# Two projection rounds of a hybrid attention layer computed chunk by chunk together, in eight accumulation banks, with every engine's order written out as a list

## The chip, the cores and the metric

The kernel runs on all 8 cores of one Trainium2 chip. Each core computes 64 of the 512 query rows and does all of the key and value work itself; nothing is exchanged. The metric is the device time of the slowest core in microseconds (us), the median over runs.

## What is computed

One layer on x (512 x 1024) and a memory (256 x 1024). Cut to what the change touches:

```python
h = rms_norm(x, g_in)                # x / sqrt(mean(x*x) + eps) * g
u = h @ w_in                         # one input projection, split by columns:
(q_a, k_a, v_a, q_idx, k_idx, w_idx, z_a, c_q, c_kv, k_rope, z_b, q_m, z_m) = split(u)
y_a = dsa_attention(...)             # indexer scores -> top 128 keys -> attention with ALiBi
y_b = mla_attention(...)             # keys and values from rms_norm(c_kv) @ w_ukv, keys normalised
y_m = memory_attention(...)          # against rms_norm(mem) @ w_mk, w_mv
x + concat(y_a*silu(z_a), y_b*silu(z_b), y_m*silu(z_m)) @ w_out
```

The norms of rows are put on after the matmuls: the kernel multiplies x by the gain alone, and needs the sum over channels of x*x (x_acc) to scale what comes out. Matmuls are made of two-part numbers: every operand is split into a high part (rounded to the matmul's type, made by ScalarE) and a low part (the rest, made by VectorE), and a product takes three matmuls, hi*hi, hi*lo and lo*hi. For a core's own 64 rows both parts stand side by side in one stationary tile, so two matmuls do.

## The kernel before, in words

The weights come in six rounds of eight chunks; a chunk is 128 rows of the contraction. Round 0 (KEY_LATENT, 224 columns) makes the latent c_kv and the rotary and indexer keys (kr); round 1 (KEYS_A, 1160 columns) makes q_idx, w_idx with c_q (wc), and the keys ka of four key tiles; round 2 (VALUES_A, 1024 columns) q_a, q_m and the values va; round 3 the gates, 4 the memory keys and values, 5 the output. "Rounds 1 and 2" of the change's title are these first two, numbers 0 and 1 here. A bank of PSUM holds each accumulation: c_kv bank 2, kr bank 3, q_idx bank 7, wc bank 2, ka banks 3 to 6. Banks 0 and 1 take all short products in turn, and bank 2 the transposes of the attention.

Before, c_kv and wc share bank 2 and kr and the first ka share bank 3, so round 1 can't begin until round 0 has been finished and its banks copied out.

For each chunk SyncE issues the DMA into one of 6 raw slots, ScalarE makes w_hi in one of 4 slots, VectorE makes w_lo over the raw data, TensorE multiplies. A slot is free when TensorE has used the chunk. For each chunk of x (xT_raw) ScalarE makes hT_hi and VectorE hT_lo; the eight squares are made half by ScalarE and half by GpSimd, and GpSimd adds them up into x_acc. When x_acc is complete TensorE sums it over partitions (x_sum, L1246), GpSimd takes the root (rx, L570) and from it the latent's factor cr (L604). With cr, four products b_kv (each two banks, L1278 to L1280) are copied out scaled as kn and vb; GpSimd squares kn (kn_sq), VectorE sums the squares by head, GpSimd takes their roots, VectorE scales (k_nat), TensorE transposes (b_T). The same goes for ka.

Engines run their own instructions strictly in the order written, and wait for each other by semaphores. The order is a table PLACES: each step has its place in the list of each of five engines. All the projection matmuls fill the places on TensorE that the table leaves open, chunk by chunk, each chunk in two parts.

## Time and profile before

| | us |
|---|---|
| median of 3 runs | 162.12 |
| lowest and highest | 161.65, 162.14 |
| span of the profiled core (slowest of 8) | 159.3 |
| spans of the 8 cores | 155.6 to 159.3 |
| TensorE (PE) busy | 139.3 (87%) |
| VectorE (DVE) busy | 132.3 (83%) |
| ScalarE (ACT) busy | 97.6 (61%) |
| GpSimd (POOL) busy | 61.6 (39%) |
| moved by DMA | 27.42 MB, mean 172 GB/s |

The profile follows one execution, on its slowest core, number 4; that execution's own time is not listed beside its span, so what lies around the span is taken as the difference to the median, 2.8 us. Busy time of PE counts a matmul from its start to its modelled end; since the next one starts earlier, the step from start to start is what a matmul costs in a dense row. PEclk is the granted clock of TensorE: 1.00 is 2.4 GHz, 0.50 is 1.2 GHz, and a value between them is a mean over a stretch that has both. The profile's times of DMA landing are from issue to the last byte.

### The profile page before, as it was taken

Reading aid. Unit: us, or ns where it says so; the run is one execution under the profiler, and the core shown is the slowest. Engines: PE = TensorE matmul, PEld = TensorE weight load, DVE = VectorE, ACT = ScalarE, POOL = GpSimd, SP = SyncE. Lnnn points to the kernel's source line nnn. Section 1 sums busy time; section 2 is a strip of 40 time slices with the busy share of each in tenths; the row PEclk is TensorE's granted clock in tenths of the full one; section 3 lists DMA queues with packets and bytes.
Section 4 is the critical chain, followed back from the end, with each engine's and each line's share of the span. In section 5 each row is a group of like instructions: output and inputs, shape, how many; then the busy total and the mean of one; then the engine's idle time right before and its main releaser. Section 6 shows DMA issues by size and latency. Waiting matters only on the chain.

```text
span 159.3 us, 2195 instructions; the slowest of 8 cores (155.6 to 159.3 us)
## 1 busy us (share of the span) xinstructions
PE 139.3 (87%) x702; PEld 111.0 (70%) x702; DVE 132.3 (83%) x226; ACT 97.6 (61%) x164; POOL 61.6 (39%) x66
## 2 busy tenths in 40 slices
PE   6866586999999999399999999999999978987870
PEld 2333254899998999299899997586877744764540
DVE  5499989491958898987998999999999949499873
ACT  3577186504596557058258589679575969987400
POOL 0297754086399996877100006003005082400000
PEclk9999999659999999869999999999999999999999
DMA  4999999963444565055565346857009984660002
GB/s 141 223 295 286 267 275 308 327 202 110 145 134 134 150 224 159 0 148 247 154 216 158 134 132 170 269 158 178 24 8 372 234 271 173 202 193 0 0 0 66
DMA packets 9788, 27.42 MB, mean 172 GB/s; under 512 B 1073, under 2 KB 2225, under 8 KB 9649
## 3 DMA queue, kind: packets, MB, share of 16 engines
q1 hardware_dynamic: 9634, 27.18, 56.7%
q10 hardware_dynamic: 144, 0.11, 0.2%
q8 instruction: 5, 0.08, 0.2%
q14 instruction: 5, 0.04, 0.1%
HBM read 27.03 MB, written 0.26 MB: 171 GB/s over the span
## 4 chain that ended last, share of the span: by engine, by line
PE 51%; DVE 22%; POOL 10%; issue 7%; ACT 4%; DMA 3%; SPq 1%; ACTq 0%; DVEq 0%; POOLq 0%
PE bank L1174 31%; DVE w_lo L870 8%; PE bank L1164 6%; POOL kroot L570 5%; DVE hT_lo L873 4%; DMA xT_raw<-in_xT 3%; PE bank L1427 3%; POOL kss L617 3%; PE bank L1394 2%; DVE y_nat L1139 2%; ACT hT_hi L673 1%; PE bank L1401 1%; POOL kss L569 1%; PE bank L1373 1%; DVE own_raw L917 1%
## 5 line engine op out<-in xcount | busy, mean ns | idle before, releaser
L870 DVE TENSOR_TENSOR w_lo<-w_raw,w_hi 128x1024 fp32r<-128x1024 f32 (+3 forms) x48 | 53.5, 1136 | 1.2 <-ACT w_hi L673 1.2
L673 ACT ACTIVATE w_hi<-w_raw 128x1024 fp32r<-128x1024 f32 (+3 forms) x48 | 42.1, 893 | 14.3 <-PE bank L1174 11.3
L1174 PE MATMUL bank<-w_hi,hT_hi 128*128 128x384 f32 x64 | 22.5, 351 | 0.0
L1174 PE MATMUL bank<-w_lo,hT_hi 128*128 128x384 f32 x64 | 22.1, 346 | 0.0
L1174 PE MATMUL bank<-w_hi,hT_lo 128*128 128x384 f32 x64 | 22.1, 345 | 0.0
L1174 PE MATMUL bank<-w_hi,own 128*128 128x512 f32 (+3 forms) x48 | 19.3, 401 | 0.2 <-DVE ckv_lo L873 0.2
L1174 PE MATMUL bank<-w_lo,own 128*128 128x512 f32 (+3 forms) x48 | 16.5, 356 | 0.1
L1174 PEld LDWEIGHTS bank<-w_hi,hT_lo 128*128 128x128 f32 x64 | 12.5, 196 | 0.0
L1174 PEld LDWEIGHTS bank<-w_hi,hT_hi 128*128 128x128 f32 x64 | 12.5, 195 | 0.0
L1174 PEld LDWEIGHTS bank<-w_lo,hT_hi 128*128 128x128 f32 x64 | 12.5, 195 | 0.0
L873 DVE SCALAR_TENSOR_TENSOR hT_lo<-xT_raw,gain,hT_hi 128x512 fp32r<-128x512 f32 x8 | 8.6, 1073 | 3.4 <-ACT hT_hi L673 3.4
L587 POOL TENSOR_TENSOR x_acc<-x_acc,x_sq 128x512 f32<-128x512 f32 x7 | 9.8, 1404 | 3.9 <-ACT x_sq L673 3.5
L1174 PEld LDWEIGHTS bank<-w_hi,own 128*128 128x128 f32 x48 | 9.5, 198 | 2.3 <-issue 0.5
L1042 DVE MAX8 top<-score 128x8 f32<-128x512 f32 x16 | 11.0, 685 | 0.0
L1043 DVE MATCH_REPLACE8 score<-top,score 128x512 f32<-128x512 f32 x16 | 10.8, 676 | 0.0
L1174 PEld LDWEIGHTS bank<-w_lo,own 128*128 128x128 f32 x48 | 9.5, 197 | 1.8 <-issue 0.5
L1174 PE MATMUL bank<-hT_lo,w_hi 128*128 128x512 f32 (+1 forms) x16 | 6.9, 428 | 3.2 <-DVE hT_lo L873 3.1
L1174 PE MATMUL bank<-hT_hi,w_lo 128*128 128x512 f32 (+1 forms) x16 | 6.7, 420 | 2.2 <-DVE w_lo L870 2.2
L673 ACT ACTIVATE kn<-bank,cr 128x384 f32<-128x384 f32 x4 | 2.3, 581 | 9.9 <-POOL cr L604 7.9
L1174 PE MATMUL bank<-w_hi,mT_hi 128*128 128x512 f32 x16 | 8.3, 517 | 0.0
L569 POOL TENSOR_SCALAR bqss<-bqss 128x6 f32<-128x6 f32 x1 | 0.2, 200 | 20.2 <-DVE bqss L1051 20.2
L673 ACT ACTIVATE hT_hi<-xT_raw,gain 128x512 fp32r<-128x512 f32 x8 | 5.7, 715 | 3.3 <-DMA xT_raw<-in_xT 2.0
(223 smaller groups left out, 325.3 us busy)
## 6 DMA issues: line engine op xcount, KB each, us to landing
w_raw<-in_w SPq DMA_DIRECT2D x24, 512.0 KB, 4.0
w_raw<-in_w SPq DMA_DIRECT2D x8, 580.0 KB, 6.4
xT_raw<-in_xT SPq DMA_DIRECT2D x8, 256.0 KB, 6.6
w_raw<-in_w SPq DMA_DIRECT2D x8, 256.0 KB, 3.5
memT_raw<-in_memT SPq DMA_DIRECT2D x1, 1024.0 KB, 4.8
mem_nat<-in_mem SPq DMA_DIRECT2D x1, 1024.0 KB, 6.7
w_raw<-in_w SPq DMA_DIRECT2D x8, 112.0 KB, 6.4
uq<-in_w_uq SPq DMA_DIRECT2D x1, 576.0 KB, 8.0
```

The costliest lines, as they stand in the source:

```text
L570: return nc.gpsimd.tensor_tensor(dst, src, half[:, 0:src.shape[-1]], ALU.pow)
L587: ins = nc.gpsimd.tensor_tensor(x_acc[:, :], x_acc[:, :], x_sq[:, k % 2, :], ALU.add)
L617: then(nc.gpsimd.tensor_scalar(k, k, krss[:, t:t + 1], None, ALU.add))
L673: return nc.scalar.activation(dst, src, func, **kw)
L870: return nc.vector.tensor_tensor(dst, src, hi.bitcast(F32), ALU.subtract)
L873: return nc.vector.scalar_tensor_tensor(dst, src, scale, hi.bitcast(F32), ALU.mult, ALU.subtract)
L1042: then(nc.vector.max(top8[:, :], score[:, :]))
L1043: score_steps[0] = mark(nc.vector.match_replace(score[:, :], top8[:, :], score[:, :], MARK))
L1139: ins = nc.vector.scalar_tensor_tensor(y_nat[LOW, col], bank[rows, part], row_inv[rows, u0 + j:u0 + j + 1], gates[rows, col], ALU.mult, AL ...
L1164: return nc.tensor.transpose(dst, src, ident[0:n, 0:n])
L1174: ins = nc.tensor.matmul(dst, stationary, moving, start=(k == 0 and n == 0), stop=(k == KC - 1 and n == len(passes) - 1))
L1427: ins = nc.tensor.matmul(bank[:, tile(j)], probT[:, u % 3, tile(m)], v[:, m, first + P * j:first + P * j + P], start=(m == 0), stop=(m == ...
```

## The change

The accumulators of the latent and of kr move to banks 0 and 1, so that rounds 0 and 1 have eight banks in all and their chunks can be mixed. Chunks of round 0 get raw slots, low parts and six high slots of their own (w_key_raw, w_key_lo, w_key_hi), laid over kbT and vb. A chunk of rounds 1 and 2 is now three parts on TensorE: own rows, key tiles 0 and 1, key tiles 2 and 3. ScalarE squares all eight chunks of x ("sq") and VectorE adds them up ("add"). Every evacuation of kn, vb, ka and va is on ScalarE, which also makes the squares kn_sq and ka_sq straight from the bank. The table of places gives way to one list of steps for each engine.

```diff
-ACC_BANKS = {
-    KEY_LATENT: [("ckv", 2)] + [("kr", 3)],
-    KEYS_A: [("q_idx", 7), ("wc", 2)] + [(("ka", t), 3 + t) for t in range(NT)],
...
+PARTS = {
+    KEY_LATENT: [["ckv"], ["kr"]],
+    KEYS_A: [["q_idx", "wc"], [("ka", 0), ("ka", 1)], [("ka", 2), ("ka", 3)]],
...
+ACC_BANK = {"ckv": 0, "kr": 1, "q_idx": 7, "wc": 2, "qa": 7, "qm": 2, ("z", 0): 5, ("z", 1): 6,
...
-N_RAW, N_HI = 6, 4
+N_RAW, N_HI, N_KEY_HI = 6, 4, 6
...
-    "x_sum": [(_, 8, _, 25, 18)],
...
+ORDER = {
+    LOADS: """
+        weights.8 weights.3 weights.1 weights.0 own.0 weights.2 x.0 weights.4 x.2 x.1 weights.9 x.3 weights.6
+        weights.10 x.6 weights.11 x.4 weights.12 x.5 weights.14 weights.5 weights.7 x.7 u_split.0 weights.13
...
+    TENSOR: """
+        p.8.0 p.0.0 p.0.1 p.8.1 p.8.2 p.9.0 p.9.1 p.9.2 p.1.0 p.10.0 p.10.1 p.2.0 p.1.1 p.10.2 p.3.0 p.2.1
+        p.11.0 p.11.1 p.3.1 p.11.2 p.4.0 p.12.0 p.5.0 p.4.1 p.12.1 p.12.2 p.6.0 p.13.0 p.13.1 p.7.0 p.13.2 p.5.1
+        p.14.0 p.6.1 p.7.1 p.15.0 x_sum.0 p.14.1 c_sum.0 p.14.2 kr_T.0 p.15.1 kidx_T.0 p.15.2 b_kv.0 p.16.0
+        q_idx_T.0 wc_T.0 rel.0 rel.1 rel.2 p.16.1 p.16.2 rel.3 b_kv.1 p.17.0 b_kv.2 score.0 p.17.1 p.17.2 b_kv.3
...
+        kbT, at_kbT = place("kbT", [BH, SEQ])
+        vb, at_vb = place("vb", [NT, B_W])
+        w_key_raw, _ = place("w_key_raw", [KC, ROUNDS[KEY_LATENT]], F32, at_kbT)
+        w_key_lo, _ = place("w_key_lo", [KC, ROUNDS[KEY_LATENT]], F32R, at_kbT)
+        w_key_hi, _ = place("w_key_hi", [N_KEY_HI, ROUNDS[KEY_LATENT]], F32R, at_vb)
...
                 if kind == "mask":
+
+                    wait_filled(sp, "kr")
...
             for event in program(GPSIMD):
...
-                if kind == "x":
...
-                    if k % 2:
-
-                        pool.wait_ge(xT_in[k], 16)
-                        then(square(x_sq[:, 1, :], xT_raw[:, k, :]))
...
-                if kind == "kn":
-                    t = index
-                    wait_copied(pool, ("b_kv", t, 0))
-                    square(kn_sq[:, t, :], kn[:, t, :]).then_inc(kn_squared, 1)
...
-                    square(ka_sq[:, t, :], ka[:, t, :]).then_inc(ka_squared, 1)
...
+                if kind == "sq":
+                    c = index
+                    act.wait_ge(xT_in[c], 16)
+                    if c >= 3:
+                        act.wait_ge(x_added, c - 2)
+                    copy(x_sq[:, c % 2, :] if c else x_acc[:, :], xT_raw[:, c, :], ACT.Square).then_inc(x_squared, 1)
...
+                    bank = wait_filled(act, ("b_kv", t, 0))[:, 0:B_W]
+                    if t >= 2:
+                        act.wait_ge(kss_ready, t - 1)
+                    copy(kn_sq[:, t % 2, :], bank, ACT.Square, scale=cr[:, t:t + 1]).then_inc(kn_squared, 1)
+                    copy(kn[:, t, :], bank, scale=cr[:, t:t + 1]).then_inc(free(("b_kv", t, 0)), 1)
...
+                    copy(ka_sq[:, t, :], bank, ACT.Square, scale=rx[:, t:t + 1]).then_inc(ka_squared, 1)
+                    copy(ka[:, t, :], bank, scale=rx[:, t:t + 1]).then_inc(free(("ka", t)), 1)
...
+                if kind == "add":
+                    c = index
+                    dve.wait_ge(x_squared, c + 1)
...
+                    nc.vector.tensor_tensor(x_acc[:, :], x_acc[:, :], x_sq[:, c % 2, :], ALU.add)\
+                        .then_inc(x_acc_ready if c == KC - 1 else x_added, 1)
...
+                if r == KEYS_A and part == 0 and k == 0:
+                    pe.wait_ge(own_lo_ready, 1)
```

In the lists a step is its kind and index; p.9.1 is part 1 of chunk 9, chunks 0 to 7 are round 0 and 8 to 15 round 1.

On TensorE the program began, behind the warm-up matmuls, with chunk 0 of round 0 (bank 2 is c_kv, bank 3 kr):

```order
L1174 MATMUL bank2<-hT_hi_50,w_hi_63 128x512
L1174 MATMUL bank2<-hT_lo_51,w_hi_63 128x512
L1174 MATMUL bank2<-hT_hi_50,w_lo_62 128x512
L1174 MATMUL bank3<-hT_hi_50,w_hi_63 96x512
L1174 MATMUL bank3<-hT_lo_51,w_hi_63 96x512
L1174 MATMUL bank3<-hT_hi_50,w_lo_62 96x512
```

Now it begins with the own rows of chunk 8 (bank 7 q_idx, bank 2 wc), which need the 580 KB chunk and the core's own columns of x, then chunk 0 (banks 0 and 1), then key tiles:

```order
L1110 MATMUL bank7<-w_hi_63,own_53 128x512
L1112 MATMUL bank7<-w_lo_62,own_53 128x512
L1110 MATMUL bank2<-w_hi_63,own_53 128x264
L1112 MATMUL bank2<-w_lo_62,own_53 128x264
L1129 MATMUL bank0<-hT_hi_50,w_key_hi_89 128x512
L1131 MATMUL bank0<-hT_hi_50,w_key_lo_88 128x512
L1133 MATMUL bank0<-hT_lo_51,w_key_hi_89 128x512
L1129 MATMUL bank1<-hT_hi_50,w_key_hi_89 96x512
L1131 MATMUL bank1<-hT_hi_50,w_key_lo_88 96x512
L1133 MATMUL bank1<-hT_lo_51,w_key_hi_89 96x512
L1119 MATMUL bank3<-w_hi_63,hT_hi_50 128x384
L1120 MATMUL bank3<-w_hi_63,hT_lo_51 128x384
```

The first work of TensorE has moved from round 0 to round 1, and round 0 is spread among chunks of round 1.

On ScalarE, where the first kn stands, a copy of kn was followed by other copies and high parts:

```order
L673 ACTIVATE kn<-bank,cr 128x384
L673 ACTIVATE vb<-bank,cr 128x384
L673 ACTIVATE uq_hi<-uq 128x1152
L673 ACTIVATE w_hi<-w_raw 128x1160
L673 ACTIVATE kn<-bank,cr 128x384 x2
```

Now squares stand beside the copies, and the first two ka, the first kn and vb come in a row ahead of the transposed indexer query q_idx and of cq:

```order
L606 ACTIVATE ka_sq<-bank,rx 128x384
L606 ACTIVATE ka<-bank,rx 128x384
L606 ACTIVATE kidx_hi<-bank 128x512
L606 ACTIVATE w_hi<-w_raw 128x1024
L606 ACTIVATE kn_sq<-bank,cr 128x384
L606 ACTIVATE kn<-bank,cr 128x384
L606 ACTIVATE ka_sq<-bank,rx 128x384
L606 ACTIVATE ka<-bank,rx 128x384
L606 ACTIVATE vb<-bank,cr 128x384
L606 ACTIVATE q_idx<-bank 64x512
L606 ACTIVATE cq<-bank,gain 128x64 x2
L606 ACTIVATE cq_sq<-bank 128x2x64 x2
```

What was spread over GpSimd, VectorE and ScalarE at this place is now ScalarE's alone.

At the end of TensorE's list the two halves of the output (banks 5 and 6) took turns behind the last transposes of y:

```order
L1164 MATMUL bank1<-tab_121,y_nat_117 128x64 x2
L1174 MATMUL bank6<-w_hi_63,yT_119 128x512
L1174 MATMUL bank6<-w_lo_62,yT_119 128x512
L1174 MATMUL bank5<-w_hi_63,yT_119 128x512
L1174 MATMUL bank5<-w_lo_62,yT_119 128x512
L1174 MATMUL bank6<-w_hi_63,yT_119 128x512
L1174 MATMUL bank6<-w_lo_62,yT_119 128x512
L1174 MATMUL bank5<-w_hi_63,yT_119 128x512
L1174 MATMUL bank5<-w_lo_62,yT_119 128x512
L1174 MATMUL bank6<-w_hi_63,yT_119 128x512
L1174 MATMUL bank6<-w_lo_62,yT_119 128x512
```

Now bank 5 is finished first, and bank 6 after it:

```order
L1110 MATMUL bank6<-w_hi_63,yT_122 128x512
L1112 MATMUL bank6<-w_lo_62,yT_122 128x512
L1092 MATMUL bank1<-tab_124,y_nat_120 128x64 x2
L1110 MATMUL bank5<-w_hi_63,yT_122 128x512
L1112 MATMUL bank5<-w_lo_62,yT_122 128x512
L1110 MATMUL bank5<-w_hi_63,yT_122 128x512
L1112 MATMUL bank5<-w_lo_62,yT_122 128x512
L1110 MATMUL bank6<-w_hi_63,yT_122 128x512
L1112 MATMUL bank6<-w_lo_62,yT_122 128x512
L1110 MATMUL bank6<-w_hi_63,yT_122 128x512
L1112 MATMUL bank6<-w_lo_62,yT_122 128x512
```

Two matmuls of bank 6 that stood ahead of the last ones of bank 5 now stand behind them.

## Rows read from the trace of the kernel before

**Rows 1.** The page's 40 slices of 3.98 us, core 4.

```profile
PEclk9999999659999999869999999999999999999999
GB/s 141 223 295 286 267 275 308 327 202 110 145 134 134 150 224 159 0 148 247 154 216 158 134 132 170 269 158 178 24 8 372 234 271 173 202 193 0 0 0 66
```

**Rows 2.** Stages, core 4: length, busy PE, PEld, DVE, ACT, POOL, PEclk, DMA share, GB/s.

```profile
5.52:25.86 20.34, 14.11 (x49) 7.67 (x48) 18.24 (x21) 11.77 (x22) 14.67 (x11) 1.00 0.97 283
25.86:30.10 4.24, 3.40 (x20) 3.06 (x20) 3.66 (x6) 4.18 (x6) 0.00 (x0) 0.90 1.00 314
30.10:36.50 6.40, 6.40 (x25) 6.26 (x24) 3.99 (x4) 0.00 (x0) 3.99 (x5) 0.53 0.76 256
...
64.50:67.00 2.50, 0.07 (x2) 0.04 (x1) 2.39 (x7) 0.00 (x0) 2.41 (x2) 0.96 0.00 0
67.00:70.20 3.20, 3.20 (x9) 2.81 (x10) 2.68 (x3) 1.73 (x3) 1.34 (x2) 0.50 0.30 46
...
128.00:140.00 12.00, 10.49 (x53) 7.17 (x52) 7.83 (x17) 10.67 (x19) 5.97 (x7) 1.00 0.62 224
```

**Rows 3.** Timeline of PE: start, length, what.

```profile
5.52 0.51 PE L1174 MATMUL bank<-hT_hi,w_hi 128*128 128x512 f32 x1
...
10.33 0.39 PE L1174 MATMUL bank<-hT_hi,w_hi 128*96 128x512 f32 x1
10.56 0.39 PE L1174 MATMUL bank<-hT_lo,w_hi 128*96 128x512 f32 x1
...
43.92 0.40 PE L1174 MATMUL bank<-w_hi,own 128*128 128x512 f32 x1
...
46.73 0.34 PE L1278 MATMUL bank<-ukv_hi,ckv_hi 128*128 128x384 f32 x1
...
59.63 0.34 PE L1174 MATMUL bank<-w_lo,hT_hi 128*128 128x384 f32 x1
```

**Rows 4.** Waits between 5 and 26 us: total, times, longest.

```profile
PE bank L1174 <- DVE hT_lo L873: 3.1, 4, 1.5
PE bank L1174 <- DVE w_lo L870: 2.2, 3, 0.9
```

**Rows 5.** Timeline of DVE, two of eight small low parts.

```profile
5.85 0.39 DVE L870 TENSOR_TENSOR w_lo<-w_raw,w_hi 128x224 fp32r<-128x224 f32 x1
...
8.47 1.46 DVE L870 TENSOR_TENSOR w_lo<-w_raw,w_hi 128x224 fp32r<-128x224 f32 x1
```

**Rows 6.** Timeline of POOL: the first adds, then the roots of rx and cr.

```profile
8.08 3.00 POOL L587 TENSOR_TENSOR x_acc<-x_acc,x_sq 128x512 f32<-128x512 f32 x2
...
33.43 2.02 POOL L570 TENSOR_TENSOR rx<-ssx,half 128x4 f32<-128x4 f32 x1
...
36.62 1.02 POOL L570 TENSOR_TENSOR cr<-css,half 128x4 f32<-128x4 f32 x1
```

**Rows 7.** Timeline of ACT: chunks 1 and 5 of x, waiting for their DMA.

```profile
6.82 0.72 ACT L673 ACTIVATE hT_hi<-xT_raw,gain 128x512 fp32r<-128x512 f32 x1 [1.35 <-DMA xT_raw<-in_xT]
...
15.21 0.72 ACT L673 ACTIVATE hT_hi<-xT_raw,gain 128x512 fp32r<-128x512 f32 x1 [0.42 <-DMA xT_raw<-in_xT]
```

**Rows 8.** Groups by shape, ACT and DVE: busy us, mean ns, idle before.

```profile
L673 ACT ACTIVATE w_hi<-w_raw 128x1160 fp32r<-128x1160 f32 x8 | 9.1, 1170 | 0.0
...
L673 ACT ACTIVATE kn<-bank,cr 128x384 f32<-128x384 f32 x4 | 2.3, 581 | 9.9 <-POOL cr L604 7.9 <-PE bank L1280 2.0
```

**Rows 9.** Groups by shape, DVE.

```profile
L870 DVE TENSOR_TENSOR w_lo<-w_raw,w_hi 128x1160 fp32r<-128x1160 f32 x8 | 10.6, 1358 | 0.0
```

**Rows 10.** Timeline of PE: the first matmul of the indexer.

```profile
66.96 0.79 PE L1304 MATMUL bank<-kidx_hi,q_idx 128*128 128x512 f32 x1 [2.44 <-DVE q_idx L870]
```

**Rows 11.** Stages of core 3, columns as in rows 2.

```profile
6.00:8.00 2.00, 0.36 (x2) 0.00 (x0) 1.97 (x5) 0.19 (x1) 1.74 (x2) 1.00 1.00 255
8.00:12.00 4.00, 3.66 (x9) 2.67 (x10) 4.00 (x6) 3.42 (x8) 2.18 (x2) 0.57 0.99 303
```

**Rows 12.** DMA issues, core 4: size and median us to landing.

```profile
w_raw<-in_w SPq DMA_DIRECT2D x8, 580.0 KB, 6.4
```

More of the change, by code:

```diff
@@ L231, in program, with parse @@
+def parse(token):
+    kind, *index = token.split(".")
+    index = tuple(map(int, index))
+    return kind, index[0] if len(index) == 1 else index
 def program(engine):
-    steps = {places[engine]: (kind, index) for kind, rows in PLACES.items() for index, places in enumerate(rows)
-             if places[engine] is not None}
-    if engine == TENSOR:
-        between = [n for n in range(len(steps) + 2 * N_CHUNKS) if n not in steps]
-        steps.update(zip(between, [("project", p) for p in range(2 * N_CHUNKS)]))
@@ L238, in program @@
-    return [steps[n] for n in sorted(steps)]
+    return [parse(token) for token in ORDER[engine].split()]
 def build_layer(nc, in_, out):
-    assert len(PLACES["topk"]) == TOPK // 8
     ctx = ExitStack()
@@ L991, in _ @@
                     dve.wait_ge(krot_ready, 1)
+                    wait_copied(dve, ("b_kv", t, 0))
                     r = kroot[:, BH * t:BH * t + BH].unsqueeze(2)
@@ L1073, in _ @@
                     dve.wait_ge(ka_root_ready, 1)
+                    for t in range(NT):
+                        wait_copied(dve, ("ka", t))
                     k = ka[:, :, :].rearrange("p t (h d) -> p (t h) d", h=AH)
@@ L1215, in project @@
-                if r in (KEYS_A, VALUES_A):
-                    first, n_first, name = (("q_idx", "wc"), Q_IDX_W, "ka") if r == KEYS_A else (("qa", "qm"), A_W, "va")
-                    n_own = ROUNDS[r] - A_W
-                    if not second:
-                        with_own(first[0], own[:, k, :], slice(0, n_first))
-                        with_own(first[1], own[:, k, :], slice(n_first, n_own))
-                    for t in ((2, 3) if second else (0, 1)):
-                        ins = with_keys((name, t), hT_hi, hT_lo, t, slice(n_own, ROUNDS[r]))
@@ new lines, in closes @@
+                def closes(key, ins):
+                    if k == KC - 1:
+                        ins.then_inc(filled(key), 1)
+                    return ins
+                if r == KEY_LATENT and part == 0:
+                    ins = with_all_keys("ckv", psum[uses["ckv"][0]][:, :], slice(0, KVL))
+                if r == KEY_LATENT and part == 1:
+                    ins = with_all_keys("kr", psum[uses["kr"][0]][0:ROPE + HD, :], slice(KVL, ROUNDS[r]))
+                if r in (KEYS_A, VALUES_A):
+                    n_first = Q_IDX_W if r == KEYS_A else A_W
+                    n_own = ROUNDS[r] - A_W
+                    if part == 0:
+                        with_own(keys[0], own[:, k, :], slice(0, n_first))
+                        ins = with_own(keys[1], own[:, k, :], slice(n_first, n_own))
+                    else:
+                        pe.wait_ge(xT_lo_ready, k + 1)
+                        for key in keys:
+                            ins = with_keys(key, hT_hi, hT_lo, key[1], slice(n_own, ROUNDS[r]))
```

358 lines of the change are left out of this document (153 added, 205 removed).

## The prediction

> **What bounds the kernel now.** I read the spans and the page's slices first, then the stages of core 4, then PE's timeline with its waits, and last the engines that PE waits for. The slices show a granted clock of 1.00 with two hollows, and a DMA stream of 223 to 327 GB/s from 4 to 32 us that falls to about half of that afterwards [rows 1]. So the front is fed by DMA and the rest is not. PE is the engine to account for. In a dense row a matmul of 512 columns costs 0.23 us from start to start, and one chunk of round 1 costs 46.73 - 43.92 = 2.81 us [rows 3]. A chunk of round 0 is six of the 512s, 1.38 us. The front then reads so: PE starts real work at 5.52, behind the warm-up [rows 3]; round 0 is 8 x 1.38 = 11.0 us of work but lasts until 25.86 [rows 2], so some 9.3 us are lost there, 5.3 of them in the two listed waits for hT_lo and w_lo [rows 4], the rest in pipeline restarts. The stage up to 30.10 has 0.84 us idle and 0.4 lost at a clock of 0.90 [rows 2]. From 30.10 to 36.50 PE is busy without a gap, at a clock of 0.53 [rows 2]: half of 6.4 us, 3.2 us, is lost to the clock. Round 1 ends at 59.63 + 0.34 = 59.97 [rows 3]. Then come one wait of 2.44 us for q_idx [rows 10] and 3.2 us at half clock behind it, 1.6 us lost [rows 2], and a stage of 12.0 us with 10.49 busy, 1.5 us lost, where the A branch starts after the top-k [rows 2].
>
> Why VectorE is late in the front: a small w_lo takes 0.39 us alone and 1.46 us beside GpSimd's adds, which run at the same time, two in 3.00 us [rows 5, 6]. From 5.52 to 25.86 VectorE is busy 18.24 of 20.34 us [rows 2].
>
> **The change, part by part.**
>
> The first start moves back. The first real matmul now needs chunk 8 (580 KB), and the own columns of x (256 KB), fifth in the queue. With the gains (107.5 KB) the bytes queued to the end of own are 107.5 + 580 + 3 x 112 + 256 = 1,280 KB. Two landings give a rate: chunk 1 of x, at 731 KB of the old queue (gains, x, w, x), at 6.82 us, and chunk 5, at 2,699 KB, at 15.21 us [rows 7], which is 1,968 KB in 8.39 us, 235 KB/us. So own lands at 6.82 + 549/235 = 9.2 us, and two passes over it on VectorE and one on ScalarE (0.65 us each, an estimate from half of the 1,358 ns of a 1160-wide pass [rows 9]) give 11.1 us. The start is 5.6 us later: **+5.6**. From below, if it lands with the 6.4 us median of a large load [rows 12] from an issue at about 2.6 us, it is +5.4; from above, +8 if it competes with the loads issued behind it.
>
> Stalls in the front. From 11.1 us on PE has 4.2 us of work (own rows, chunk 0, key tiles) and then wants chunk 9, at 2,851 KB of the new queue: 15.9 us by the same rate, 17.0 to 18.4 with its two halves (1,170 and 1,358 ns [rows 8, 9]). That is 2 to 3 us of waiting. After it PE needs 4.2 us for a pair of chunks (2.81 + 1.38) and the queue needs 948 KB for a pair with its x, 3.3 us at the 283 GB/s of the front [rows 2]. The last chunk of round 1 ends at 9,100 KB: by the moved bytes of the first eight slices (3.98 us x 2,122 GB/s = 8.4 MB at 31.9 us [rows 1]) it passes at about 34 us, lands 3 to 4.5 us later and is split by 41; PE wants it at 42 (11.1, 2.5 of stalls, 11.0 of round 0, seven chunks of 2.81 less the 2.1 of p.14.1 and p.14.2). I take 3.5 us of stalls in all, in place of the 10.6 lost up to 30.10 (9.3, 0.84, 0.4): **-7.1**. VectorE can follow: with GpSimd's adds gone, its eight hT_lo, sixteen w_lo, seven adds of 0.6 us and the own rows are 26 us of work up to 41.
>
> The half-clock stage of 30.10 to 36.50 came behind twenty us of broken PE work [rows 2]. That stretch is now dense from 18 us on; I take the whole stage as gone: **-3.2**. But PE now idles from the warm-up's end at about 5.5 to 11.1. On core 3 PE was busy for 0.36 of 2 us and the next 4 us stood at 0.57 [rows 11], and core 4 did the same behind 64.5 [rows 2]. So the start is at half clock for 3 to 4 us: **+1.7**, from 0 (hidden by the wait for chunk 9) to 3.2 (as long as the stage of rows 2).
>
> The middle, from x_sum to the score. Here every copy out of banks 0 and 1 is ScalarE's, and PE takes these two banks in turn. ScalarE's list from wc_nat to the last kn is 20.6 us of work by about half a microsecond for each 384-wide pass (581 ns recorded, less the overlap [rows 8]) and 1.1 for each w_hi; eight of these passes are the new squares and three the copies that were VectorE's. PE has about 19 us in the same stretch. By hand: kidx_T waits for rx 0.5, wc_T for vb.0 0.5, rel.0 for both halves of q_idx 0.6, rel.1 for wc_T behind a w_lo on VectorE 1.4, va for ka.2 0.5, b_kv and score for kn 0.9: 4.4 us, and another half-clock stage, 1.6. Before it was 2.44, some 0.6 in small gaps, and 1.6: **+1.4**. If ScalarE hides everything it is -3; if all of the new passes show (8 x 0.48 + 3 x 0.5 = 5.3), +5.3.
>
> By the Trainium skill ("SBUF — State Buffer", section "Who interferes with whom") a VectorE instruction with two SBUF inputs and a GpSimd instruction that reads SBUF shut each other out for their whole length. That speaks for the front and against this place, since the roots stay on GpSimd while VectorE is full: by it kidx_T would wait about 1 us longer, and the sum would be 1 us higher; were the two merely sharing, nothing would be added. In the rows the root of rx took 2.02 us and that of cr, of the same shape, 1.02 [rows 6], which bears the rule out.
>
> The squares and adds themselves cost nothing: ScalarE was busy 11.77 of 20.34 us in the front [rows 2], and four more squares are 2.1 us.
>
> The end. Bank 5 is complete two matmuls sooner, and its two VectorE passes and half of the store begin earlier: 2 x 0.23 [rows 3], **-0.5**.
>
> Later stalls. Score and top-k begin some 12 us earlier, so the A branch should find its bias ready; the 1.5 us lost between 128 and 140 [rows 2] go: **-1.5**, from 0 to -4 (the same stage may hide more than idle time, in the steps of single matmuls).
>
> Sum: 159.3 + 5.6 - 7.1 - 3.2 + 1.7 + 1.4 - 0.5 - 1.5 = 155.7 us of span. Around the span lie 162.12 - 159.3 = 2.8 us; 158.5 us in all, 2.2% under the median.
>
> **The rivals.**
>
> A. *VectorE's relief carries on.* VectorE loses no more time to GpSimd's adds and squares and has the top-k done early; then the gaps of the middle stay at 2 us instead of 4.4 and the later ones shrink by as much again as I took off. 158.5 - 2.4 - 1.5 = 154.6. For it: PE is short of w_lo at several places; against it: the middle leans on ScalarE and the two banks.
>
> B. *The front stays fed by the queue.* If 235 KB/us holds to the end, chunk 15 lands at 42.5 and is split at 45, so p.15.0 is 3 us late, and PE works in pieces all the way, as before 26 us; then the half-clock stage comes back, 3.2, less the 1.7 at the start: 158.5 + 3 + 1.5 = 163.0. For it: 6.4 us to landing already now [rows 12]. Against it: the stream rose to 308 and 327 GB/s after 24 us [rows 1].
>
> C. *Slower: ScalarE is the bound between x_sum and the score.* If all 5.3 us of new passes push PE, instead of 1.4 less the change of the clock, and the half-clock stage is as long as the old one in the front (3.2 for 1.6): 158.5 + 5.3 - 1.4 + 1.6 = 164.0; with the GpSimd roots shut out at each of four kn, 1 us each, 168. It decides from the point at which ScalarE loses over 2 us waiting for cr, since its 20.6 us stand in a stretch of about 23. For it: it waited 7.9 us for cr before [rows 8]; against it: kn.0 now stands behind 4 us of other work.
>
> **How the numbers follow.** The forecast, 156.5 to 160.7, has 0.52; A 0.20; B 0.17; C 0.11. Within 0.3% (0.5 us, about what a measurement of this kernel can tell from no change) is 161.6 to 162.6: 0.07, mostly from B. Slower: C and the rest of B, 0.17. Faster: 0.76. The range, 153.8 to 163.9, takes in A and B and stops short of C.
>
> **What would show it.** In the changed profile: first real matmul of PE at 11 us and half clock there; no stage at 0.5 between 30 and 37; the last matmul of round 1 near 53 us; a clock hollow or gaps of 4 to 5 us in all between 45 and 65; w_lo of 224 columns at 0.4 us each; top-k from about 66. If round 1 ends after 56, B was right; if PE waits mostly for ScalarE around b_kv, C. The forecast fails most easily in the middle, whose gaps I worked out from queues.

## The result, and the profile after

The changed kernel takes 168.9 us (169.7 as the median of all five executions, 168.86 to 170.45), and the kernel before, beside it, 161.65. The ratio is 1.048, with an interval of 1.043 to 1.053: by it some 7.8 us slower, where 3.6 us faster was forecast. In the profiled execution (168.92 us, span 166.2) core 3 is the slowest, and all rows of the kernel after are from that core. The eight spans are 162.4 to 166.2 us, so it is not one core that is late. In some executions of any of these kernels one die runs at a lower clock for long; medians, ratios and intervals leave those out from here on, while the expectations quote medians over all executions (169.7, 165.7, 158.9, 158.3), up to 0.8 us higher.

The page's slices of the kernel after:

```profile
span 166.2 us, 2230 instructions; the slowest of 8 cores (162.4 to 166.2 us)
...
PE   6329999999999879799999949939999998869680
...
PEclk9965998888999978999999999996999999999969
```

The PE row of the kernel before, in slices of 3.98 us:

```profile
PE   6866586999999999399999999999999978987870
```

PE is full from about 15 us on, as forecast. But the clock's row has four 8s at 25 to 41 us, where before it had 9s, a 6 and a 5 [rows 1], and the PE row falls to 4 and 3 between 95 and 112 us, where before it had 9s alone; the 6s near its end stand against 7s and 8s. The stages of core 3 (length, then busy time of PE, PEld, DVE, ACT and POOL, clock, DMA share, GB/s):

```profile
23.00:41.00 18.00, 18.00 (x84) 16.12 (x84) 14.79 (x21) 10.85 (x15) 0.87 (x2) 0.82 0.98 319
41.00:53.30 12.30, 12.05 (x74) 10.85 (x73) 4.19 (x9) 7.24 (x12) 3.92 (x7) 0.98 0.11 33
...
60.00:64.00 4.00, 4.00 (x13) 3.66 (x14) 4.00 (x5) 2.98 (x6) 0.00 (x0) 0.57 0.00 0
80.00:112.00 32.00, 26.89 (x148) 22.32 (x148) 28.65 (x53) 24.12 (x43) 4.78 (x6) 0.97 0.54 173
140.00:162.00 22.00, 16.76 (x91) 12.47 (x89) 15.99 (x33) 12.25 (x23) 2.77 (x2) 0.94 0.29 95
```

In 80 to 112 us PE is idle for 5.1 us. In the kernel before (core 4) it was idle for 0.02 us of the same stretch:

```profile
80.00:112.00 32.00, 31.98 (x178) 26.46 (x177) 30.79 (x55) 25.14 (x45) 3.85 (x5) 1.00 0.60 178
```

PE's timeline, start and length, gives the landmarks of the front. The first row is the first real matmul, the next two are the end of round 1, the last two belong to the scores of the indexer:

```profile
11.52 0.79 PE L1110 MATMUL bank<-w_hi,own 128*128 128x512 f32 x1 [5.87 <-DVE own L814]
...
53.13 0.34 PE L1122 MATMUL bank<-w_lo,hT_hi 128*128 128x384 f32 x1
53.30 0.34 PE L1209 MATMUL bank<-ukv_hi,ckv_hi 128*128 128x384 f32 x1
...
57.98 0.47 PE L1235 MATMUL bank<-kidx_hi,q_idx 128*128 128x512 f32 x1 [0.46 <-DVE q_idx L814]
...
59.90 0.50 PE L1235 MATMUL bank<-kidx_hi,q_idx 128*128 128x512 f32 x1 [1.22 <-DVE cq L817]
```

Real work starts at 11.52 (5.52 before [rows 3]), round 1 ends at 53.13 + 0.34 = 53.5 (59.97 before), and the first indexer matmul is at 57.98 (66.96 before [rows 10]). The end of round 1 flatters the new kernel: before, the four products b_kv (4.1 us at full clock) stood inside round 1, from 33.68 to 47.9 us, and now all four stand behind it. On VectorE the small low parts no longer stretch [rows 5]; the adds are there instead (line and form, count, busy us and mean ns, idle before):

```profile
L862 DVE TENSOR_TENSOR x_acc<-x_acc,x_sq 128x512 f32<-128x512 f32 x7 | 4.8, 688 | 0.2 <-ACT x_sq L606 0.2
L814 DVE TENSOR_TENSOR w_key_lo<-w_key_raw,w_key_hi 128x224 fp32r<-128x224 f32 x8 | 2.8, 385 | 0.3 <-ACT w_key_hi L606 0.3
```

So the landmarks forecast for the front came, and the loss shows behind it. What PE waits for from 80 us to the end (waiting instruction, releaser, us in all, times, longest):

```profile
PE bank L1092 <- ACT prob L784: 2.5, 1, 2.5
PE bank L1092 <- DVE y_nat L1067: 2.4, 2, 1.5
PE bank L1092 <- ACT probT L606: 2.0, 2, 1.4
PE bank L1092 <- ACT kbT L606: 1.8, 1, 1.8
PE bank L1110 <- DVE yT L814: 0.8, 1, 0.8
PE bank L1110 <- ACT va L606: 0.6, 2, 0.3
PE bank L1272 <- ACT kbT L606: 0.2, 1, 0.2
```

That is 10.3 us; the same list of the kernel before, on core 4, adds up to 3.5:

```profile
PE bank L1164 <- DVE y_nat L1139: 1.1, 2, 0.7
PE bank L1401 <- DVE yT L870: 0.9, 1, 0.9
PE bank L1174 <- DVE w_lo L870: 0.6, 1, 0.6
PE bank L1405 <- DVE yT L870: 0.6, 1, 0.6
PE bank L1427 <- ACT probT L673: 0.3, 1, 0.3
```

The difference is 6.8 us, of a loss of 7.8.

### The profile page after: what moved, and what is told of

It is laid out like the page before. It is cut to its first block, busy times and chain, and to the rows that moved or that the text cites. A ratio compares the mean times of both kernels' runs of the same rounds, so it can differ in the third digit from the quotient of the medians.

```text
span 166.2 us, 2230 instructions; the slowest of 8 cores (162.4 to 166.2 us)
## 1 busy us (share of the span) xinstructions
PE 140.7 (85%) x702; PEld 115.1 (69%) x702; DVE 124.6 (75%) x230; ACT 105.4 (63%) x179; POOL 37.0 (22%) x47
## 4 chain that ended last, share of the span: by engine, by line
PE 59%; DMA 12%; ACT 11%; issue 6%; DVE 6%; SPq 3%; ACTq 0%; DVEq 0%
DMA w_raw<-in_w 12%; PE bank L1119 8%; PE bank L1120 7%; PE bank L1122 7%; PE bank L1110 7%; PE bank L1112 7%; PE bank L1092 5%; ACT w_hi L606 4%; PE bank L1358 3%; PE bank L1129 2%; PE bank L1131 2%; PE bank L1133 2%; DVE y_nat L1067 2%; SPq L497 1%; SPq L468 1%
## 5 line engine op out<-in xcount | busy, mean ns | idle before, releaser
L814 DVE TENSOR_TENSOR w_lo<-w_raw,w_hi 128x1024 fp32r<-128x1024 f32 (+2 forms) x40 | 46.1, 1155 | 14.3 <-ACT w_hi L606 14.2
L606 ACT ACTIVATE w_hi<-w_raw 128x1024 fp32r<-128x1024 f32 (+2 forms) x40 | 39.3, 992 | 15.8 <-DMA w_raw<-in_w 6.8
L1119 PE MATMUL bank<-w_hi,hT_hi 128*128 128x384 f32 x64 | 23.9, 374 | 0.2 <-DVE hT_lo L817 0.2
L1112 PE MATMUL bank<-w_lo,own 128*128 128x512 f32 (+3 forms) x48 | 17.3, 373 | 0.2 <-DVE w_lo L814 0.2
L1110 PE MATMUL bank<-w_hi,yT 128*128 128x512 f32 x16 | 8.1, 507 | 0.8 <-DVE yT L814 0.8
L1129 PE MATMUL bank<-hT_hi,w_key_hi 128*128 128x512 f32 (+1 forms) x16 | 7.2, 448 | 0.0
L1131 PE MATMUL bank<-hT_hi,w_key_lo 128*128 128x512 f32 (+1 forms) x16 | 7.2, 448 | 0.0
L1133 PE MATMUL bank<-hT_lo,w_key_hi 128*128 128x512 f32 (+1 forms) x16 | 7.2, 447 | 0.0
L1112 PE MATMUL bank<-w_lo,yT 128*128 128x512 f32 x16 | 7.1, 446 | 0.0
L525 POOL TENSOR_TENSOR kroot<-kss,half 128x6 f32<-128x6 f32 x4 | 6.6, 1657 | 0.3
```

The lines of the kernel that those rows point to most:

```text
L606: return nc.scalar.activation(dst, src, func, **kw)
L814: return nc.vector.tensor_tensor(dst, src, hi.bitcast(F32), ALU.subtract)
L1110: nc.tensor.matmul(bank, stationary, hi[:, cols], start=(k == 0), stop=False)
L1112: return closes(key, nc.tensor.matmul(bank, stationary, lo[:, cols], start=False, stop=(k == KC - 1)))
L1119: nc.tensor.matmul(bank, t_hi[:, k, tile(t)], hi[:, cols], start=(k == 0), stop=False)
L1129: nc.tensor.matmul(bank, hi[:, cols], hT_hi[:, k, :], start=(k == 0), stop=False)
```

## The experiments

Sixteen kernels were run, two of them twice, in five groups. Each group shares its runs of the kernel before, whose medians were 161.2, 160.6, 161.1, 161.0 and 161.3 us; ratios are to these. "Before's order" is the order of the kernel before, written as lists for the new kernel, which keeps its own banks and slots. For most kernels I also give the sum of what PE waits for from 78 us on, read as above.

### Which stretch of the new order costs the time

**e_hybrid**: the new kernel to chunk 21, before's order from chunk 22 on.

```diff
 TENSOR: ... p.21.0 p.21.1 p.21.2
-    p.22.0 p.22.1 p.23.0 p.22.2 b_T.2 b_T.3 p.23.1 b_T.4 p.23.2 b_T.5 ka_T.0 b_q_T.0 p.24.0 ...
+    p.22.0 p.22.1 b_T.2 b_T.3 p.22.2 b_T.4 b_T.5 p.23.0 p.23.1 p.23.2 ka_T.0 p.24.0 p.24.1 p.25.0 b_q_T.0 ...
```

> The changed kernel up to chunk 21, then the order of the kernel before on every engine (TensorE from chunk 22, ScalarE from chunk 25, VectorE from chunk 24, loads from chunk 24). Theory L (the new order of the later part costs 7 to 8 us that the front had not lost): 161 to 163, as before the change or a little better. Rival R: ScalarE's new work stays, so 167 to 169.

Measured: 162.3 us (1.006 of before, 1.002 to 1.009), as theory L had it. The later order alone costs 6.6 us. PE's waits after 78 us are 4.5 us in all, and those for ScalarE's prob, probT and kbT have shrunk from 6.5 us to 1.4:

```profile
PE bank L1092 <- DVE y_nat L1067: 1.1, 2, 0.7
PE bank L1332 <- DVE yT L814: 0.9, 1, 0.9
PE bank L1272 <- ACT kbT L606: 0.7, 1, 0.7
PE bank L1336 <- DVE yT L814: 0.6, 1, 0.6
PE bank L1092 <- ACT prob L784: 0.4, 1, 0.4
PE bank L1358 <- ACT probT L606: 0.3, 1, 0.3
...
```

**e_tail**: the new kernel to chunk 35, before's order behind it.

```diff
 TENSOR: ... p.35.0 p.35.1 T.2
-    S.3 p.36.0 PV.2 ... PV.5 km_T.0 y.1 p.42.0 p.42.1 S.6 p.43.0 p.43.1 p.44.0 S.7 ...
+    PV.2 p.36.0 ... PV.5 km_T.0 p.42.0 p.42.1 y.1 S.6 S.7 p.43.0 T.6 p.43.1 PV.6 ...
```

> The new kernel up to chunk 35, then before's order. It splits what the new later order costs. By PE's lost time in the traces, from 80 to 110 us the new kernel loses 7.6 us and before 0.7, from 140 to the end 7.9 and 4.4. Theory L1 (both stretches cost by themselves): the first loss stays, the second goes, 169.7 - 3.5 = 166.2, 165.5 to 167. Rival L2 (the late waits are only the echo of the first stretch, since VectorE and ScalarE arrive there late whatever their lists): 169 to 170, with the waits for y_nat after 140 us still there. Rival L3 (all of it is made after chunk 35, and the loss at 80 to 110 would be caught up): 162.5 to 163.5.

Measured: 166.9 us (1.040, 1.032 to 1.049), near theory L1. Chunks 22 to 35 cost 4.7 us. What follows costs 2.0 by the medians and 1.3 by the ratios (1.048 less 1.040, whose intervals overlap), so that share is the less certain one. An example of it stands in the lists above. The new order has only km_T between the products that y_nat is made of and the transposes of y.1, and PE waits 1.49 us there (0.93 in this run, with the two halves of chunk 42 between as well).

**e_seq**: the new kernel with rounds 0 and 1 one after the other, in before's order of loads; from chunk 15 on as the new kernel.

> The changed kernel with only its front put back in sequence: round 0 whole, then round 1, loads in the old order, everything from chunk 15's last parts on as in the change. If interleaving is what gains in the front (some 3 us, as forecast), this is 3 us slower than the changed kernel, 172 to 173; if the interleaving gives nothing because the clock falls to 0.81 for it, it is the same, 169 to 170; it shows no 0.81 stage if density in the front is its cause.

Measured: 165.4 us (1.024, 1.020 to 1.029), below what either reading expected. The interleaving costs 3.5 us rather than winning anything. It is also not what brings the clock of 0.81: all eight cores showed it here too, in two stretches between about 16 and 54 us.

**e_best**: the same sequential front, with before's order from chunk 22 on.

> The new kernel with rounds 0 and 1 one after the other and, from chunk 24 on, before's order; the middle (chunks 15 to 23) is the new one. Theory L: the run with the sequential front took 165.7 and the later order costs 7.4, so 158.3, if the two add up; 158 to 160. Rival (the two overlap: the later part is limited by work on VectorE and ScalarE that a quicker front does not shorten, so a gain in the front is lost again in later waits): 161 to 162.5, about the run with the interleaved front and before's later order (162.3).

Measured: 158.8 us (0.990, 0.982 to 0.997). The two costs add up. With the later order of before the interleaving costs 3.4 us (3.5 with the new one), and with the sequential front the later order costs 6.6 (6.6 with the interleaved one). The waits after 78 us are 4.1 us.

### Whether single waits can be taken out of the new order

**e_memlate**: in the new kernel, the load of mem and its two steps go back behind chunk 38.

```diff
-LOADS: ... weights.29 mem_sum.0 weights.31 ...
+LOADS: ... weights.39 weights.38 mem_sum.0 ...
-SCALAR: ... weights.29 mem_sum.0 S.0 weights.31 weights.30 q_T.0 S.1 ...
+SCALAR: ... weights.29 S.0 weights.31 weights.30 q_T.0 S.1 ... weights.38 mem_sum.0 ...
```

> The changed kernel with one step put back: the 1 MB load of mem for its row sums, and the two steps that use it on ScalarE and GpSimd, stand after chunk 38 again, as before the change, instead of after chunk 29. Theory L (the new order between chunk 24 and chunk 32 costs, since this load lies ahead of chunks 31 and 30 and its squares ahead of S.0): the waits of TensorE for ScalarE near 98 to 112 us shrink, 169.7 falls by 3 to 5 us, to 165 to 167. Rival R (ScalarE is simply overloaded by the new squares and copies): no more than 1 us. Rival K (the clock of 0.81 in the front is what costs): no change, 169 to 170.

Measured: 172.0 us, 3.1 slower than the new kernel; no expectation held. PE's wait for the second prob stays (2.96 us), so the squares of mem were not its cause, and ScalarE now waits 2.94 us for the load of mem at 133 us, with w_hi queued behind it.

**e_probs**: in ScalarE's list of the new kernel, the squares of mem and the copy of q_T go behind the second exponential.

```diff
-SCALAR: ... weights.29 mem_sum.0 S.0 weights.31 weights.30 q_T.0 S.1 T.0 ka_T.1
+SCALAR: ... weights.29 S.0 weights.30 S.1 T.0 weights.31 q_T.0 mem_sum.0 ka_T.1
```

> The new kernel with one stretch of ScalarE's list changed: the squares of mem and the copy of q_T go behind the two exponentials and the transposed copy of the first A head (in the new kernel they stand ahead of the second exponential), and GpSimd's root of mem stands behind that of q. Theory P (the 2.51 us in which PE waits for the second prob at 111.7, and the half clock behind it, about 1 us more, come from this order): that wait falls under 0.8 us and the kernel takes 166.2 to 167.5. Rival E (PE would only wait for the next late thing, w_lo or q, because VectorE's and ScalarE's work as a whole is late in this stretch): the wait goes but another of 1.5 to 3 us comes within 10 us, 169 to 170.

Measured: 168.8 us, as the new kernel. The wait for the second prob is gone, and 2.17 us of waiting for a w_lo stands at 113 us: the rival E. PE's waits after 78 us are 9.8 us.

**e_mid**: before's order for chunks 22 to 28 alone.

> The new kernel, but with before's order for chunks 22 to 28 and the steps between them; from chunk 29 on the new order again. The new order of chunks 22 to 35 costs 4.7 us (166.9 for the new kernel with before's order after chunk 35, 162.3 with it after chunk 21). Theory L4 (it sits where PE waits 1.80 us for the copy to kbT and then twice for va, at 98 to 100 us, in chunks 22 to 28): 169.7 - 4.7 = 165.0, up to 166.5, and no wait over 0.5 us between 85 and 103 us. Rival L5 (it sits in chunks 29 to 35, at the second prob): 169 to 170. Rival E (the two are one queue, VectorE and ScalarE being behind as a whole, and what one stretch saves the next asks back): 167.5 to 169, with longer waits behind 105 us.

Measured: 168.6 us, as rival E had it. The waits at 85 to 103 us went and the time did not: the wait for the second prob grew to 3.30 us. ScalarE's timeline of this run (core 6) shows what it stood behind, high parts whose loads had not landed, with the load of mem (1 MB) queued ahead of them:

```profile
106.99 1.06 ACT L606 ACTIVATE w_hi<-w_raw 128x1024 fp32r<-128x1024 f32 x1 [2.47 <-DMA w_raw<-in_w]
108.57 1.06 ACT L606 ACTIVATE w_hi<-w_raw 128x1024 fp32r<-128x1024 f32 x1 [0.52 <-DMA w_raw<-in_w]
109.53 0.76 ACT L784 ACTIVATE prob<-bank,neg_max,q_scale 128x512 f32<-128x512 f32 x1
```

So in chunks 22 to 35 one wait replaces another. The time goes roughly with the sum of PE's waits, whichever they are, though not one for one. With the interleaved front:

| kernel | PE's waits after 78 us | time, us |
|---|---|---|
| e_hybrid | 4.5 | 162.3 |
| e_tail | 6.9 | 166.9 |
| e_probs | 9.8 | 168.8 |
| e_mid | 10.1 | 168.6 |
| the new kernel | 10.3 | 168.9 |
| e_memlate | 13.6 | 172.0 |

### Whether the amount of VectorE's work carries it

VectorE is busy 9.3 to 9.9 of every 10 us between 80 and 120 us in the kernel before (8.9 between 70 and 80, where the expectation below has 9.3). Two runs took 5.5 us of its work away there:

```diff
-                if kind == "topk":
+                if kind == "topk" and index not in (4, 5, 6, 7):
```

**e_topk_b**, on the kernel before:

> The kernel before with four of the sixteen steps of the top-k left out (steps 4 to 7, so the output is not the reference's); nothing else changed. In before VectorE is busy 9.3 to 9.9 of every 10 us between 70 and 120 us. Theory V (from about 70 us on VectorE's queue, not PE, carries the kernel): 4 x (687 + 676 ns) = 5.5 us of it go, and the time falls by 4 to 5.5 us, to 155.5 to 157. Rival P (PE bounds, VectorE is merely busy): 160.5 to 161.5.

Measured: 159.8 and 161.1 us, against 160.6 to 162.8 of the kernel before (median 161.0): about 0.6 us, from two executions. That is near P and far from V.

**e_topk_a**, on the new kernel:

> The new kernel (169.7 us) with the same four steps of the top-k left out (the output is not the reference's). VectorE has 88.1 us of work left at 60 us in it, before had 86.6, and it is busy only 8.1, 9.1 and 8.8 of 10 us between 90 and 120, where before had 9.6, 9.9 and 9.8. Theory V (VectorE's queue carries the later part here too, and the new order adds idle time to it): 3.5 to 5.5 us less, 164 to 166.2. Rival O (in the new order the chain of PE, ScalarE and VectorE waiting in turn carries it, and VectorE's amount of work does not): under 2 us less, 167.7 to 169.7.

Measured: 166.4 us, 2.5 less than the new kernel, which looks like V or nearly. The slices say otherwise. In this execution the stretch of 23 to 41 us stood at full clock on all eight cores, though nothing ahead of 64 us differs from the new kernel. The clock of the slices:

```profile
PEclk9999999999999959999999999978999999999958
```

The other three executions were most likely the same, since the mean clocks of all four (0.949 to 0.962) are those of e_zero, below, where the stage is absent too (0.951 to 0.956), and not those of the new kernel (0.926 to 0.933 in its three). e_zero, with the whole top-k, takes 166.5 us, and the waits after 78 us are 10.5 us here, as in the new kernel. The shorter top-k thus gave about nothing here either.

### The clock of 0.81

In the new kernel every core falls to 0.81 at about 22 us and stays there until about 41; cores 0 to 3 show it once more, for some 4 us near 82. In the profiled execution of the kernel before no core showed this value; its low stages are at 0.50.

**e_zero**: the new kernel, with the scaled x and the core's own columns made zero; all instructions and waits are the same.

```diff
-copy(hT_hi[:, c, :], xT_raw[:, c, :], scale=gain[:, G_IN + c:G_IN + c + 1])
+copy(hT_hi[:, c, :], xT_raw[:, c, :], scale=0.0)
...
```

> The changed kernel, same instructions and order, but the scaled x (both parts, and the own columns) is made zero, so that TensorE multiplies zeros in rounds 0 to 3; the output is not the reference's. Rival K (the granted clock of 0.81 on all cores from 23 to 41 us is a limit on dense, real data): the clock stands at 1.00 there, round 1 ends 3 us earlier and the time falls by 3 us or a little less, to 166.5. Theory L: also possible, since the front is ahead either way, but the later stalls stay. If the 0.81 stays with zeros, it has nothing to do with the data multiplied but with density or the DMA stream.

Measured: 166.5 us (1.032, 1.026 to 1.038), 2.4 us less, with 1.00 from 20 to 44 us on every core. The half clock at the start and the later waits stay. The slices' clock:

```profile
PEclk9965999999999959999999969978999999999999
```

18 us at 0.82 lose 18 x 0.18 = 3.2 us of PE's work, and the time says that 2.4 of them count. By the Trainium skill ("TensorE: Matmul & The Clock Gate") a current limiter takes a whole die to 13/16 of its clock once three of its cores run dense matmuls, and not with zeros as data. The value 0.81 and the effect of zeros agree with it. The profile of the kernel before does not: PE was busy for 21.86 of 22 us from 38 to 60 us and for 59.90 of 60 from 70 to 130 on core 0, much the same on the others (57.98 on core 6), and 0.81 was nowhere. Nor was it always a whole die: in e_roles, below, cores 4 and 5 stood at 0.81 from 48 to 52 us while cores 6 and 7, as busy, stood at 1.00.

**e_bestzero**: the same edit on the kernel with the sequential front.

> The kernel with the sequential front, the new roles and middle and before's later order (158.9 us), with the scaled x and the own columns of x made zero (the output is not the reference's; all instructions, bytes and waits are the same). Theory K (the clock of 0.81, which stood for 14 us twice on every core of die 0 and one and a half times as long in sum on die 1, goes with zeros, and the front then ends sooner): 28 us x 0.19 = 5.3 us less at most, some of it hidden behind the loads, so 154 to 156.5, and 1.00 on all cores from 16 to 58 us. Rival F (the front is held by its loads, so a faster PE only waits longer): 158 to 159 with the clock at 1.00.

Measured: 156.9 us against 158.8, with no 0.81 on any core: 1.9 us of the 5.3, from three executions of each (156.7, 156.9 and 158.3 here). In the sequential front more than half of what the slower clock takes is hidden, in the interleaved one about a quarter. That the loads hide it, as F supposes, fits and was not shown.

**e_junk**: before's order with all new roles, and ten copies of 256 KB beside the loads of chunks 14 to 23.

```diff
+if kind == "junk":
+    sp.dma_start(scratch[P * index:P * index + P, :], in_["w3"][...]).then_inc(junk_in, 16)
```

> The kernel with before's order and the new roles (158.3 us), with ten more copies of 256 KB, from one place in the chip's memory to another, each queued behind the load of one of the chunks 14 to 23; nothing reads them. Theory T (the clock of 0.81 comes where PE is dense on all cores and the DMA stream is full at the same time, as in 23 to 41 us of the new kernel, and not where the stream is half full, as at 37 to 60 of before): all cores fall to 0.81 in the stretch of the copies, about 36 to 58 us, and 22 us x 0.19 = 4 us are lost, 161.5 to 163. Rival D (the stream has nothing to do with it): the clock stays as it is in this kernel, 1.00 but for a few us on two cores, and it takes 158 to 159.5. Rival Q (the loads get late because of the copies): waits for DMA between 36 and 60 us, at 1.00.

Measured: 163.6 us, 5.5 more than e_roles. Six cores showed 0.81 somewhere in 42 to 62 us; without the copies two had. But e_topk_a shows that the same front falls to 0.81 in one execution and not in another, so one profile each cannot carry T. Rival Q accounts for most of the time, a little later than it expected: the slowest core's ScalarE waits 5.18 us for a load at 83 us, and PE then 4.27 us for kbT. How much the 14 us at 0.81 on that core add was not separated. When the clock falls to 0.81 stays open.

### The start, and the parts of the change by themselves

**e_early**: e_hybrid with chunks 0 and 1 and their x ahead of chunk 8.

```diff
-TENSOR: p.8.0 p.0.0 p.0.1 p.8.1 p.8.2 p.9.0 ...
+TENSOR: p.0.0 p.0.1 p.1.0 p.1.1 p.8.0 p.8.1 p.8.2 p.2.0 p.2.1 p.9.0 ...
```

> The new kernel up to chunk 21 and before's order behind it (162.3 us), with the start of the interleaved front changed: chunks 0 and 1 of round 0, with their x, are loaded and multiplied before the own columns and chunk 8. Theory H (what the interleaved front costs against the sequential one, 162.3 against 158.9, is mostly the 5.9 us in which PE has nothing to do at the start): PE starts at 6 to 7 us, 2.8 us of work stand ahead of chunk 8, and the kernel takes 159.3 to 160.5. Rival F (the end of the front is set by the bytes of the queue and by the clock of 0.81, not by its start): 161.8 to 163.5.

Measured: 161.8 us against 162.3, as F had it. PE starts at 5.1 us and then waits 1.86, 1.22, 0.98 and, at 24 us, 3.44 us. The hole at the start had only moved. That the clock has a share in this, as F said, was not separated.

**e_roles**: before's order everywhere; who does what is new, and so are the banks and slots of the new kernel, which stay.

> Before's order of work on all engines; only who does what is changed as in the new kernel: squares of x and both copies of banks 0 and 1 on ScalarE, the adds of x squared on VectorE. Theory L (what slows the new kernel is its order of the later part, 7.4 us by the two runs that share everything else): nothing of that is here, VectorE is relieved in the front; 159 to 161.5 us, w_lo of 224 columns at 0.4 us, no stage at 0.81. Rival R (ScalarE's new passes are themselves the cost, by filling it where PE waits for it): above 163, with long waits for ScalarE's kn, vb and ka between 44 and 70 us. Rival M (the gain of a relieved front is nothing, because the front is fed by DMA): 161.2, as before.

Measured: 158.1 us (0.982, 0.971 to 0.993). The roles, with the banks and slots, win 2.5 us. One sign of theory L missed: cores 4 and 5 did show 0.81, for some 6 us.

**e_pool**: e_roles with four low parts on GpSimd.

> The kernel with before's order and the new roles (158.3 us), with the low parts of chunks 26, 29, 31 and 34 made by GpSimd. VectorE loses 4 x 1.2 = 4.8 us of work between 80 and 115 us. Theory V: 158.3 - 4 = 154.3, up to 156. Rival S (GpSimd's subtraction of 128x1024 is slow, and VectorE's passes beside it stretch, as its small ones did beside GpSimd's adds, 0.39 to 1.46 us): nothing is won, 158 to 162, and PE waits for the w_lo that GpSimd makes.

Measured: 159.3 to 161.7 us (median 160.6, 0.996 of before), some 2 us slower than e_roles. PE waits 0.97 us for the w_lo of GpSimd and 1.06 for the prob behind it. S held, and once more the amount of VectorE's work is not what carries the time.

**e_squares**: the kernel before, with only the squares and adds of x moved.

```diff
-                if kind == "x":
...
-                        then(square(x_sq[:, 1, :], xT_raw[:, k, :]))
...
-                        ins = nc.gpsimd.tensor_tensor(x_acc[:, :], x_acc[:, :], x_sq[:, k % 2, :], ALU.add)
...
+                    copy(x_sq[:, c % 2, :] if c else x_acc[:, :], xT_raw[:, c, :], ACT.Square).then_inc(x_squared, 1)
...
+                        nc.vector.tensor_tensor(x_acc[:, :], x_acc[:, :], x_sq[:, c % 2, :], ALU.add)
```

> The kernel before with one part of the change alone: all eight squares of x on ScalarE, the seven adds on VectorE, none on GpSimd; the copies of k, v and ka stay where they were. Theory G (the 2.9 us that the new roles won are the 8 passes of VectorE that no longer stretch beside GpSimd's adds): 158 to 159.3. Rival C (the copies that left VectorE are the gain, being work of the engine that carries the kernel: vb.1, ka.0 and ka.1, 3 passes): 160.3 to 161.3.

It took 156.01 us, in a single execution. So it was run again, beside e_roles:

> The kernel before with the squares of x on ScalarE and the adds on VectorE and nothing else changed, measured again in five rounds, since only one of its four runs was undisturbed (156.0 us). Theory G (all of the gain of the new roles is the relieved front, and the copies moved to ScalarE cost a little): 156 to 158 us, below the run with all new roles (158.3). Rival (that one run was a good one of a wide spread; the copies bring nothing and cost nothing): 158 to 159.5, the same as with all new roles.

> Before's order with all new roles, measured again beside the run with the squares alone, on the same chip. It took 158.3 us (0.982 of before). Theory G: 158 to 159, 1 to 2 us above the run with the squares alone. Rival: both within 0.5 us of each other.

Measured: 156.3 us for the squares alone (0.969 of before, 0.964 to 0.973), and 157.75 for all new roles (0.977, 0.972 to 0.982). The squares alone are the fastest kernel of the study, 5.0 us under the one before and 12.7 under the new one. Its slices and two of its stages (core 0, columns as above):

```profile
PE   6696879959999994899999999999999989977860
...
PEclk9999999999999999689999999999999999999997
```

```profile
10.00:24.00 14.00, 11.00 (x46) 6.74 (x45) 12.42 (x22) 12.09 (x23) 0.00 (x0) 1.00 0.99 319
24.00:52.00 28.00, 25.95 (x153) 24.74 (x153) 19.07 (x34) 15.76 (x20) 19.76 (x24) 1.00 0.65 204
```

The half-clock stage of 30 to 36 us [rows 2] is gone on this core, and on the other seven no stage at 0.50 between 4 and 64 us is longer than about 4 us. PE comes to the sum of the latent's squares at 23.1 us (26.5 before). With all roles the half-clock stage is back on seven of eight cores, between about 24 and 34 us, behind a wait of 1.5 us for ckv_lo at 24 us; the two cores that have it longest are the slowest (155.4 and 156.0 us) and the one without it is the quickest (151.6). So what the two kernels do not share costs 1.5 us: the moved copies, and the new banks, slots and parts with them, which no run took apart. That it is this wait which brings the stage back is likely by its place, and no run tried it.

## Why the prediction was wrong

Round 1 was done at 53.5 us for the 53 forecast, and nothing was left of that lead when chunk 24 came. PE's landmarks in the profiled runs, with the medians, us:

| kernel | chunk 24 | chunk 32 | last matmul | time |
|---|---|---|---|---|
| before | 95.6 | 113.9 | 153.8 | 161.65 |
| new | 98.8 | 120.2 | 161.5 | 168.9 |
| e_hybrid | 96.4 | 115.0 | 154.6 | 162.3 |
| e_best | 92.6 | 111.2 | 151.2 | 158.8 |
| squares alone | 90.7 | 108.5 | 148.3 | 156.3 |

- **Start, +5.6:** right; 11.52 us for 11.1, a wait of 5.87 us, +6.0.
- **Stalls in the front, -7.1:** low by 3. From 11.52 us to the end of round 1 PE was idle for 0.65 us, where 3.5 were worked out.
- **The half-clock stage, -3.2:** gone as said, but a stage at 0.81 came, on all cores, worth 3.2 us by its length and 2.4 by e_zero. The prediction saw the clock only as something that PE's gaps bring down. Of this term 0 to -0.8 is left. That round 1 still ended on the forecast time is luck: this miss and the one before it cancelled.
- **Cold start, +1.7:** right; half clock from 11.5 to about 15.5, 2 us, by the steps of the matmuls on all eight cores.
- **Middle, +1.4:** nearly. PE waited 3.3 us in all between 45 and 80 us (4.4 worked out), and the stage at 0.57 followed, 1.7 us (1.6). But the waits were others than listed: 1.22 for cq was not among them. Rival C did not come: ScalarE's passes cost PE 0.9 us at kn and 0.3 at vb.
- **These five together, -1.6:** wrong as well. e_hybrid shares everything up to chunk 21 and then has before's order. It reaches chunk 24 at 96.4 us against 95.6 and takes 1.006 of the kernel before: +0.8 to +0.9. The stage at 0.81 is of the size of that miss of 2.5.
- **The end, -0.5:** not seen; the last stretch had longer waits (0.87 for y_nat, 0.76 for yT) and a half clock of its own.
- **Later stalls, -1.5: the step that failed.** The prediction took the order behind the score as unchanged except for an earlier top-k, and read nothing of the lists from chunk 22 on. They had been rewritten to the end. By e_hybrid the later order is +6.6 us where -1.5 and -0.5 were forecast, 4.7 up to chunk 35 and some 2 behind it. In its place stood waits of PE for prob, probT, kbT, y_nat, va and yT, 10.3 us against 3.5 in all. The top-k did begin early, though at 72.0 for 78.6 us and not 12 us ahead, and it ended late, its last step at 127.4 for 123.1. Nor was it what PE waited for: four of its sixteen steps less changed the time by about 0.6 us in one kernel and by nothing in the other (e_topk_b, e_topk_a).

The account by differences of runs: the roles with the new banks and slots -2.5 (e_roles; -3.5 when repeated); a denser sequential front and the new middle +0.8 (e_best against e_roles); the interleaving +3.4; the order of chunks 22 to 35 +4.7; what follows +2.0. That is +8.4, against +7.8 measured. The medians of the kernel before differ by 0.7 us between the groups, and the account is no better than that.

Two mistakes of method stand behind it. The base for the interleaving was the kernel before, with a VectorE slowed by GpSimd, while the right base was the same kernel with the new roles. Against the first, the new front is ahead at the end of round 1; against the second it loses 3.4 us (e_best). The sequential front, once VectorE is free, starts at 6.0 us and then waits some 2.4 us in all for w_key_hi, w_key_lo and hT_hi. And rival A, VectorE's relief, had the right cause and was joined to the wrong stretch. The relief by itself is worth 5.0 us in the front of the old order, more than any gain in my sum but the stalls.

By the Trainium skill ("SBUF — State Buffer", section "Who interferes with whom"), a two-input VectorE instruction and a GpSimd one shut each other out. The prediction turned this against the middle, with 1 us for a stretched root beside its sum. The root of rx took 1.01 us there, as the one of cr did, and 2.02 before [rows 6], so nothing was lost by it. Where the rule bore was the front, in the change's favour.

What stays open: which of the steps in chunks 22 to 35 has to move. Three edits of parts of the lists moved the wait and left the sum at 9.8 to 13.6 us, and only the old order as a whole took it away.

## What to carry to other kernels

When a diff rewrites an order as a whole, go through all of it: each step that needs another engine's copy wants independent work of the copy's length ahead of it, and 10 us of PE's time went at ten places where too little was left. Measure each part of a change against the kernel with the other parts already in; here one part (squares and adds off GpSimd) won 3.1% and the rest gave back two and a half times that. A lead at the front is worth something only if the steps behind it are ordered so that they can be early too.
